# Delta rule: rounds 5 to 8 as 32x32 matmuls on the diagonal blocks, with TensorE's chunk loop unrolled

## The chip, the cores and the metric

The kernel runs on one core of a Trainium2 chip. The metric is the device time of one execution in microseconds (us), the median of several runs. A profile of one execution gives the time of each instruction on each engine: TensorE (PE, with its weight loads as PEld), VectorE (DVE), ScalarE (ACT), GpSimd (POOL) and SyncE (SP).

## What is computed

One inference step of a two-layer decoder trunk for 512 prompt tokens and 64 sample tokens. Layer 0 is a gated delta net; the part that matters here is its chunked recurrence:

```
def step(S, inp):
    qi, ki, vi, gi, bi = inp
    decay = jnp.exp(jnp.where(tril, diff, -jnp.inf))
    kb = ki * bi[..., None]
    lmat = jnp.where(strict, jnp.einsum('bhid,bhjd->bhij', kb, ki) * decay, 0.0)
    rhs = jnp.concatenate([vi * bi[..., None], kb * jnp.exp(gi)[..., None]], axis=-1)
    sol = lax.linalg.triangular_solve(lmat + eye, rhs, left_side=True, lower=True,
                                      unit_diagonal=True)
    ...
    return S, o
```

The kernel inverts `lmat + eye` by products. It takes chunks of 128 tokens. The part of `lmat` inside 16x16 diagonal blocks, with its sign turned, is E. Since E to the 16th power is zero, the inverse of (1 - E) is (1 + E)(1 + E^2)(1 + E^4)(1 + E^8); the kernel forms its transpose in PT. A second series of three factors then brings in the rest of `lmat` (rounds 9 to 13).

## The kernel before

Every engine has one hand-written instruction stream; semaphores connect them. The recurrence runs as `delta(groups, it, sample, done)` on each of TensorE, VectorE, ScalarE and GpSimd. `it` is the chunk: four prompt chunks (0 to 3) with two groups of four heads, group 0 in buffer `gA` (tile `f19372_8192_129`) and group 1 in `gB` (`f11180_8192_128`), then one sample chunk with group 0 alone. A buffer has 16 slots of 128x512 fp32, four heads (`u`) side by side; group g owns the four PSUM banks 4g to 4g+3.

A chunk has 16 rounds. In each, TensorE makes its products into PSUM and signals `gpe[g]`; VectorE, ScalarE or both take them to SBUF and signal `gdv[g]` and `gac[g]`. `R_DVE` and `R_ACT` list the rounds in which each of them has work; TensorE's round r waits for that of round r-1 (`before`). `turns` sets the order of the two groups on every engine: 3 of group 0, 2 of group 1, 4 of group 0, 3 of group 1 and so on. Below "6f" is round 6 of the first group and "5s" round 5 of the second.

Rounds 4 to 9: round 4 transposes E (to slot ET) and the attention matrix; VectorE copies ET and forms PT = 1 + ET in one more operation. Rounds 5, 6 and 7 square E and its transpose, rounds 6 to 8 multiply PT by the next power, and VectorE adds each product to PT. Round 9 uses PT (L907) and VectorE then makes NN, NTT and YY (L1526), ScalarE makes DI.

The chunks 1 to 3 run in a hardware loop (L976 on TensorE, with its like on the other engines). In them ScalarE also finishes the output of the chunk before in `behind(r)`: after round 7 of the last group come `out_factors` and `out_scaled` (L2005 to L2015), with two loads of activation tables. They stand in ScalarE's queue between its copy of round 7 and its copy of round 9. In the sample chunk TensorE has a piece of the output product, 12 fp32r matmuls (`out_piece`, L831), behind each round.

## Time and profile before

| | |
|---|---|
| median of 3 runs | 2075.39 us (2065.71 to 2081.07) |
| span of the profiled execution | 2074.4 us |
| PE busy | 1906.4 us, 92% |
| DVE, ACT, POOL busy | 1023.1, 660.0, 887.2 us |

The profiled span is that of one execution between its first and last instruction; it differs from the median of the runs by 1.0 us. Busy times of PE are those of matmul records, whose ends are modelled. A matmul of fp32 operands leaves two MATMUL records and two LDWEIGHTS records, an fp32 transpose one of each.

### The profile page before, as it was taken

How to read it: one execution, taken by the hardware profiler on the slowest of the kernel's cores; microseconds unless marked ns; L12 is line 12 of the kernel's file. 1: busy time of each engine (PE TensorE's matmuls, PEld its weight loads, DVE VectorE, ACT ScalarE, POOL GpSimd, SP SyncE). 2: the span in 40 equal slices, each digit the busy share in tenths (PEclk: the TensorE clock that was granted, in tenths of full speed). 3: DMA queues.
4: the chain of work that ended last, by engine and by line, in shares of the span. 5: the costliest groups of instructions: out<-in, count | busy, mean ns of one | idle time of the engine just before them, and what ended most of it. 6: DMA issues, size and time to landing. Idle time of an engine off the chain costs nothing.

```text
span 2074.4 us, 38392 instructions
## 1 busy us (share of the span) xinstructions
PE 1906.4 (92%) x14814; PEld 1778.0 (86%) x14814; DVE 1023.1 (49%) x1627; ACT 660.0 (32%) x1101; POOL 887.2 (43%) x753
## 2 busy tenths in 40 slices
PE   6999968777888999999999899888888999999998
PEld 4999958767886999999998899655557999999997
DVE  3887544565445552452446523565563353353352
ACT  4553323343341432222222121244443332222221
POOL 3445442244053654564558232000005754465465
PEclk9999999998998999999999999999999999999999
DMA  4222310000055422222312231586782423222221
GB/s 124 61 71 67 86 27 21 1 0 0 0 133 155 134 81 82 82 84 79 89 54 81 85 118 58 188 295 255 285 286 68 123 82 87 85 81 82 81 67 54
DMA packets 250353, 201.63 MB, mean 97 GB/s; under 512 B 7541, under 2 KB 230007, under 8 KB 250017
## 3 DMA queue, kind: packets, MB, share of 16 engines
q1 hardware_dynamic: 241092, 170.48, 27.5%
q10 hardware_dynamic: 9164, 29.80, 3.9%
q8 instruction: 67, 1.10, 0.2%
q14 instruction: 30, 0.25, 0.0%
HBM read 187.72 MB, written 12.53 MB: 97 GB/s over the span
## 4 chain that ended last, share of the span: by engine, by line
PE 76%; DVE 9%; ACT 4%; issue 4%; POOL 3%; DMA 2%; ACTq 2%; SPq 1%; DVEq 0%; POOLq 0%
PE PS L662 72%; DVE f L1293 4%; PE PS L665 4%; ACT f L1849 2%; DVE f L1396 1%; POOL f L2290 1%; ACT f L1852 1%; DVE f L1290 1%; POOL r L2300 1%; ACTq L2199 1%; ACTq L2197 1%; ACT L1849 1%; DMA f<-in_cache_k 1%; DMA f<-in_a_w_in 0%; POOL f L2306 0%
## 5 line engine op out<-in xcount | busy, mean ns | idle before, releaser
L662 PE MATMUL PS<-r,r 128*128 128x288 f32 (+2 forms) x9888 | 1324.2, 296 | 14.0 <-DVE r L1293 4.1
L662 PEld LDWEIGHTS PS<-r,r 128*128 128x128 f32 x9888 | 1308.3, 190 | 18.9 <-DVE r L1293 5.1
L1293 DVE TENSOR_TENSOR f<-PS,f 128x512 f32<-128x512 f32 (+10 forms) x463 | 227.5, 517 | 555.5 <-PE PS L662 531.0
L2443 POOL TENSOR_TENSOR r<-f,r 128x1024 fp32r<-128x1024 f32 x128 | 311.6, 2437 | 310.0 <-ACT r L1852 309.5
L1852 ACT ACTIVATE r<-f 128x1024 fp32r<-128x1024 f32 (+5 forms) x263 | 259.6, 998 | 494.4 <-PE PS L662 385.9
L662 PE MATMUL PS<-f,f 128*32 128x256 f32 (+14 forms) x2124 | 239.5, 376 | 40.0 <-POOL f L2290 12.9
L665 PE MATMUL PS<-f,f 128*128 128x128 f32 (+5 forms) x1226 | 177.3, 288 | 72.5 <-DVE f L1293 29.1
L1852 ACT ACTIVATE f<-PS 128x512 f32<-128x512 f32 (+3 forms) x230 | 125.0, 561 | 371.3 <-PE PS L665 197.6
L2290 POOL TENSOR_TENSOR f<-f,f 128x512 f32<-128x512 f32 (+1 forms) x155 | 144.6, 951 | 225.7 <-DVE f L1293 151.2
L665 PEld LDWEIGHTS PS<-f,f 128*128 128x128 f32 (+5 forms) x1226 | 140.4, 149 | 108.5 <-issue 49.6
L662 PEld LDWEIGHTS PS<-f,f 128*32 128x32 f32 (+4 forms) x2124 | 146.5, 145 | 99.8 <-issue 61.1
L662 PE MATMUL PS<-f 128*128 128x128 f32 x1504 | 195.5, 290 | 33.8 <-ACT f L1852 23.3
L2300 POOL TENSOR_TENSOR r<-f,r 128x1024 fp32r<-128x1024 f32 (+1 forms) x44 | 133.5, 3039 | 210.2 <-ACT r L1852 209.1
L662 PEld LDWEIGHTS PS<-f 128*128 128x128 f32 x1504 | 187.4, 204 | 40.1 <-ACT f L1852 23.5
L2290 POOL TENSOR_TENSOR f<-f 128x1 f32<-128x1 f32 (+4 forms) x140 | 103.6, 740 | 258.9 <-PE PS L662 196.3
L1290 DVE COPY f<-PS 128x512 f32<-128x512 f32 (+7 forms) x179 | 106.8, 601 | 182.5 <-PE PS L665 103.4
L1849 ACT ACTIVATE f<-f 128x512 f32 (+7 forms) x230 | 109.7, 500 | 271.0 <-DVE f L1638 176.2
L1293 DVE TENSOR_TENSOR f<-f,f 128x1 f32<-128x1 f32 (+6 forms) x99 | 93.6, 945 | 59.6 <-DMA f<-in_b_w_q 24.5
L1638 DVE SCALAR_TENSOR_TENSOR f<-f,f,f 128x592 f32<-128x592 f32 x88 | 118.6, 1348 | 3.1
L1293 DVE TENSOR_TENSOR f<-f,PS 128x64 f32<-128x64 f32 (+2 forms) x148 | 53.8, 414 | 110.9 <-POOL f L2290 108.9
L1396 DVE SCALAR_TENSOR_TENSOR f<-f,f,f 128x600 f32<-128x600 f32 x72 | 103.6, 1439 | 2.5
L2332 POOL TENSOR_TENSOR r<-f,r 128x1024 fp32r<-128x1024 f32 x24 | 59.9, 2497 | 103.9 <-ACT r L1852 103.9
(74 smaller groups left out, 707.8 us busy)
## 6 DMA issues: line engine op xcount, KB each, us to landing
f<-in_f_w_up SPq DMA_DIRECT2D x88, 512.0 KB, 3.9
f<-in_cache_k SPq DMA_DIRECT2D x64, 512.0 KB, 4.7
f<-in_cache_v ACTq DMA_DIRECT2D x56, 512.0 KB, 6.6
f<-in_a_w_in SPq DMA_DIRECT2D x32, 512.0 KB, 4.3
f<-in_f_w_down SPq DMA_DIRECT2D x32, 512.0 KB, 3.7
f<-in_a_w_out SPq DMA_DIRECT2D x16, 512.0 KB, 4.2
f<-in_w_kv SPq DMA_DIRECT2D x8, 1024.0 KB, 5.4
out<-f SPq DMA_DIRECT2D x13, 512.0 KB, 4.7
```

The lines of the kernel that those rows point to most:

```text
L662: return nc.tensor.matmul(out, lhsT, rhs, start=start, stop=stop)
L665: return nc.tensor.transpose(out, in_, ident[0:n, 0:n])
L1290: return V.tensor_copy(out, in_)
L1293: return V.tensor_tensor(out, a, b, op)
L1396: ins = V.scalar_tensor_tensor(cv[:, 0:m], pad[:, a:a + m], tp[:, w + a:w + a + 1], cv[:, 0:m], ALU.mult, ALU.add)
L1638: ins = V.scalar_tensor_tensor(cv[:, 0:m], pad[:, a:a + m], tp[:, w + a:w + a + 1], cv[:, 0:m], ALU.mult, ALU.add)
L1849: return A.activation(out, in_, func, **kw)
L1852: return A.activation(out, in_, ACT.Copy)
L2290: return G_.tensor_tensor(out, a, b, ALU.mult)
L2300: G_.tensor_tensor(w.lo2[n], w.raw2[n], w.hi_f[n], ALU.subtract).then_inc(w_lo, 1)
L2332: G_.tensor_tensor(inW.lo2[n], inW.raw2[n], inW.hi_f[n], ALU.subtract).then_inc(w_lo, 1)
L2443: G_.tensor_tensor(upW.lo2[n], upW.raw2[n], upW.hi_f[n], ALU.subtract).then_inc(w_lo, 1)
```

## The change

Rounds 5 to 8 are carried out on the four 32x32 diagonal blocks of each head's 128x128 matrix alone. For block m (partitions 32m to 32m+31) and head n, operands are 32x32 and the result goes to partitions 32n to 32n+31 of bank m, so each pair (m, n) uses another 32x32 part of TensorE's array. The three results of a block (transpose of E, E and PT, 32 columns each) stand side by side in PSUM and are taken out together, into the packed slot PK. The addition to PT is made by TensorE, with a product by the identity ahead of the product proper. Round 8's result is put on the diagonal blocks of slot PT, whose rest is zero from two memsets made once. The loop over chunks 1 to 3 on TensorE is unrolled; the other engines keep theirs.

```
-        R_DVE = [1, 3, 4, 5, 6, 7, 8, 9, 10, 11, 12, 14, 16]
-        R_ACT = [1, 2, 4, 5, 6, 7, 9, 10, 11, 13, 15]
+        R_DVE = [1, 3, 4, 5, 7, 8, 9, 10, 11, 12, 14, 16]
+        R_ACT = [1, 2, 4, 6, 8, 9, 10, 11, 13, 15]
+        X_ET, X_E, X_PT = (slice(32 * n, 32 * n + 32) for n in range(3))
+        def part(n):
+            return slice(32 * n, 32 * n + 32)
+        def pack(G):
+            return G[:, PK, 0:4 * 96].rearrange("p (b n) -> p b n", b=4)
...
@@ TensorE
-                    elif r == 5:
-                        for u in range(4):
-                            mm(bk(2, u), sl(ET, u), sl(EE, u))
-                        for u in range(4):
-                            last = mm(bk(3, u), sl(EE, u), sl(ET, u))
-                    elif r == 6:
...
-                            last = mm(bk(0, u), sl(E8, u), sl(PT, u))
+                    elif r in (5, 6, 7, 8):
+                        K = pack(G)
+                        for m in range(4):
+                            for n in range(4):
+                                one_ = ident[part(m), part(m)]
+                                if r == 5:
+                                    c = slice(n * P + 32 * m, n * P + 32 * m + 32)
+                                    e, et, pt = G[part(m), EE, c], G[part(m), ET, c], one_
+                                else:
+                                    e, et, pt = (K[part(m), n, x] for x in (X_E, X_ET, X_PT))
+                                out = PS[part(n), b[m], :]
+                                if r < 8:
+                                    mm(out[:, X_E], et, e)
+                                if r < 7:
+                                    mm(out[:, X_ET], e, et)
+                                mm(out[:, X_PT], one_, pt, True, False)
+                                last = mm(out[:, X_PT], e, pt, False, True)
...
-            with pe.Fori(1, NT) as i:
-                delta((0, 1), i, False, i + (-1))
+            for i in range(1, NT):
+                delta((0, 1), i, False, i - 1)
@@ VectorE
                     elif r == 4:
-                        link(copy(G[:, ET, :], b[1]))
-                        ins = tt(G4(PT), u4(b[1]), bu(ident, 4), ALU.add)
+                        ins = copy(G[:, ET, :], b[1])
                     elif r == 5:
-                        ins = copy(G[:, E2, :], b[2])
-                    elif r in (6, 7, 8):
-                        dve.wait_ge(gdv[g], len(R_DVE) * it + upto(R_DVE, r - 1))
-                        ins = tt(G[:, PT, :], b[0], G[:, PT, :], ALU.add)
+                        ins = copy(pack(G), banks[:, :, 0:96])
+                    elif r == 7:
+                        ins = copy(pack(G)[:, :, 32:96], banks[:, :, 32:96])
+                    elif r == 8:
+                        for n in range(2):
+                            ins = copy(u4(G[part(n), PT, :])[:, :, part(n)], banks[part(n), :, X_PT])
...
+            V.memset(gA[:, PT, :], 0.0)
+            V.memset(gB[:, PT, :], 0.0)
@@ ScalarE
-                    elif r == 5:
-                        ins = copy(G[:, E2T, :], b[3])
                     elif r == 6:
-                        link(copy(G[:, E4, :], b[1]))
-                        ins = copy(G[:, E4T, :], b[2])
-                    elif r == 7:
-                        ins = copy(G[:, E8, :], b[1])
+                        ins = copy(pack(G), banks[:, :, 0:96])
+                    elif r == 8:
+                        for n in range(2, 4):
+                            ins = copy(u4(G[part(n), PT, :])[:, :, part(n)], banks[part(n), :, X_PT])
```

TensorE's stream in the first chunk, from 5f to 9f, before the change (`f19372_8192_129` is the first group's buffer, `f11180_8192_128` the second's, `f6336_2706_56` the constants; a row ends with the number of matmuls):

```order
L662 MATMUL PS<-f19372_8192_129 128x128 x8
L665 MATMUL PS<-f6336_2706_56,f11180_8192_128 128x128 x8
L662 MATMUL PS<-f19372_8192_129 128x128 x12
L662 MATMUL PS<-f11180_8192_128 128x128 x8
L662 MATMUL PS<-f19372_8192_129 128x128 x8
L662 MATMUL PS<-f11180_8192_128 128x128 x12
L662 MATMUL PS<-f19372_8192_129 128x128 x4
```

These are 5f, 4s, 6f, 5s, 7f, 6s and 8f. In the changed kernel 5f begins so, in the same place:

```order
L671 MATMUL PS<-f19372_8192_129 32x32 x2
L671 MATMUL PS<-f6336_2706_56 32x32
L671 MATMUL PS<-f6336_2706_56,f19372_8192_129 32x32
L671 MATMUL PS<-f19372_8192_129 32x32 x2
```

The first four matmuls are those of one pair (m, n), on one 32x32 part of the array; the next four, of which two are seen, go to the next. Rounds 5 and 6 have 64 matmuls each, round 7 has 48 and round 8 has 32.

ScalarE's stream in the loop, from 6f on, before the change:

```order
L1852 ACTIVATE f19372_8192_129<-PS 128x512
L1852 ACTIVATE f11180_8192_128<-PS 128x512
L401 REGISTER_ALU
L1852 ACTIVATE f11180_8192_128<-PS 128x512 x2
L1849 ACT_TABLE_LOAD
L1849 ACTIVATE f10077_8_93<-f10077_8_93,f9106_1_60 128x8
```

The row ahead of the table load holds the end of 6s and the copy of 7s. Now:

```order
L1863 ACTIVATE f19372_8192_129<-PS 128x384
L1863 ACTIVATE f11180_8192_128<-PS 128x384
L2044 REGISTER_ALU
L1863 ACTIVATE f19372_8192_129<-PS 32x4x32 x2
L1860 ACT_TABLE_LOAD
```

The copies of 6f, 6s and 8f stand ahead of the table load; it no longer stands behind a copy of 7s.

VectorE's stream around 4f, before the change:

```order
L1290 COPY f19372_8192_129<-PS 128x512
L1293 TENSOR_TENSOR f19372_8192_129<-PS,f6336_2706_56 128x512
L1293 TENSOR_TENSOR f11180_8192_128<-f11180_8192_128,f9864_32_89 128x512
```

And now:

```order
L1297 COPY f19372_8192_129<-PS 128x512
L1300 TENSOR_TENSOR f11180_8192_128<-f11180_8192_128,f9864_32_89 128x512
```

The second operation of 4f is gone, and that of 3s follows the copy at once.

## Rows read from the trace of the kernel before

**Rows 1.** Chain of waits, shares of the span by engine and by line.
```profile
PE 76%; DVE 9%; ACT 4%; issue 4%; POOL 3%; DMA 2%; ACTq 2%; SPq 1%; DVEq 0%; POOLq 0%
```
**Rows 2.** Windows: chunks 1, 2, 3 (busy us, records, granted clock), then two stretches.
```profile
357.80:428.00 70.20, 55.70 (x430) 51.87 (x428) 40.83 (x61) 26.63 (x64) 21.20 (x25) 0.95 0.00 1
428.00:499.40 71.40, 56.20 (x429) 52.45 (x429) 39.44 (x61) 26.65 (x63) 21.20 (x25) 0.93 0.00 0
499.40:570.90 71.50, 57.24 (x428) 53.47 (x428) 38.94 (x61) 24.54 (x59) 21.00 (x23) 0.90 0.00 0
520.00:530.00 10.00, 9.99 (x90) 9.80 (x88) 4.15 (x6) 3.81 (x7) 0.00 (x0) 1.00 0.00 0
538.90:545.60 6.70, 6.05 (x31) 6.05 (x32) 0.69 (x1) 1.20 (x3) 0.00 (x0) 0.56 0.00 0
```
**Rows 3.** Timeline of PE in chunk 3: start, us, group, [idle before <-releaser].
```profile
519.07 1.10 PE L665 MATMUL PS<-f,f 128*128 128x128 f32 x8 [1.81 <-DVE f L1293]
520.01 9.99 PE L662 MATMUL PS<-f 128*128 128x128 f32 x88
530.51 3.81 PE L662 MATMUL PS<-f 128*128 128x128 f32 x32 [0.52 <-ACT f L1852]
534.16 0.60 PE L665 MATMUL PS<-f,f 128*128 128x128 f32 x4
534.59 1.06 PE L662 MATMUL PS<-f 128*128 128x128 f32 x8
539.55 1.86 PE L662 MATMUL PS<-f 128*128 128x128 f32 x7 [3.90 <-ACT f L1852]
```
**Rows 4.** Timeline of ACT in chunk 3, from the copy of 7s.
```profile
532.57 0.60 ACT L1852 ACTIVATE f<-PS 128x512 f32<-128x512 f32 x1 [2.20 <-PE PS L662]
533.18 1.28 ACT L1849 ACT_TABLE_LOAD   x1
...
538.92 0.57 ACT L1852 ACTIVATE f<-PS 128x512 f32<-128x512 f32 x1
```
**Rows 5.** Timeline of DVE in chunk 3, from the copy of 4f.
```profile
513.21 0.69 DVE L1290 COPY f<-PS 128x512 f32<-128x512 f32 x1 [2.06 <-PE PS L665]
513.94 0.69 DVE L1293 TENSOR_TENSOR f<-PS,f 128x512 f32<-128x512 f32 x1
516.87 2.14 DVE L1293 TENSOR_TENSOR f<-PS,f 128x512 f32<-128x512 f32 x3
520.21 0.69 DVE L1290 COPY f<-PS 128x512 f32<-128x512 f32 x1 [0.59 <-PE PS L665]
```
**Rows 6.** Windows of column-tiled matmuls: 64 moving columns, then 128.
```profile
1345.39:1345.60 0.21, 0.21 (x16) 0.21 (x16) 1.00 1.06 427
628.88:633.80 4.92, 4.92 (x178) 4.92 (x179) 1.00 0.78 213
```
**Rows 7.** Timeline of PE in chunk 0.
```profile
313.00 11.50 PE L662 MATMUL PS<-f 128*128 128x128 f32 x88
331.49 2.72 PE L662 MATMUL PS<-f 128*128 128x128 f32 x22 [1.34 <-DVE f L1529]
```
**Rows 8.** Timeline of PE in the sample chunk.
```profile
591.75 2.84 PE L662 MATMUL PS<-f 128*128 128x128 f32 x24
603.42 1.95 PE L662 MATMUL PS<-f 128*128 128x128 f32 x16
608.23 3.00 PE L662 MATMUL PS<-r,r 128*128 128x384 f32 x12 [2.43 <-POOL r L2300]
...
627.74 1.22 PE L662 MATMUL PS<-r,r 128*128 128x384 f32 x6
628.88 5.21 PE L662 MATMUL PS<-f,f 128*32 128x128 f32 x178
634.71 2.38 PE L662 MATMUL PS<-f,f 128*32 128x128 f32 x78 [0.61 <-issue]
```
**Rows 9.** The same stretch: POOL's timeline.
```profile
605.82 2.36 POOL L2300 TENSOR_TENSOR r<-f,r 128x1024 fp32r<-128x1024 f32 x1 [10.05 <-ACT r L1852]
```
**Rows 10.** Page, DMA queue of instructions: packets, MB, share of 16 engines.
```profile
q8 instruction: 67, 1.10, 0.2%
```

More of the change, by code:

```diff
@@ L58 @@
 TB = (0, 24, 48)
-DELTA_LINKS, DELTA_ACT, DELTA_POOL = 20, 7, 9
+DELTA_LINKS, DELTA_ACT, DELTA_POOL = 18, 5, 9
 C_ID, C_ONE, C_PROMPT, C_SAMPLE = 0, 128, 256, 768
@@ L430, in yoco_step @@
         (QS, KS, VS, DD, DA, DE, DR, KD, KHT, EE, RR, ATT, ET, PT, E2, E2T) = range(16)
-        KH, AM_, E4, E4T, E8, NN, NTT, DI, YY, N2, N2T, N4, TT, ZZ, TQ, VN, OO = (
-            KS, E2T, DD, DA, DE, DR, EE, ET, E2, E2T, DD, DA, DE, RR, ET, DR, EE)
+        KH, AM_, PK, NN, NTT, DI, YY, N2, N2T, N4, TT, ZZ, TQ, VN, OO = (
+            KS, E2T, E2, DR, EE, ET, E2, E2T, DD, DA, DE, RR, ET, DR, EE)
         GX = E2T
@@ L886, in delta @@
                             last = tr(bk(1, u), sl(EE, u))
-                    elif r == 5:
-                        for u in range(4):
-                            mm(bk(2, u), sl(ET, u), sl(EE, u))
-                        for u in range(4):
-                            last = mm(bk(3, u), sl(EE, u), sl(ET, u))
-                    elif r == 6:
-                        for u in range(4):
-                            mm(bk(0, u), sl(E2, u), sl(PT, u))
-                        for u in range(4):
-                            mm(bk(1, u), sl(E2T, u), sl(E2, u))
-                        for u in range(4):
-                            last = mm(bk(2, u), sl(E2, u), sl(E2T, u))
-                    elif r == 7:
-                        for u in range(4):
-                            mm(bk(0, u), sl(E4, u), sl(PT, u))
-                        for u in range(4):
-                            last = mm(bk(1, u), sl(E4T, u), sl(E4, u))
-                    elif r == 8:
-                        for u in range(4):
-                            last = mm(bk(0, u), sl(E8, u), sl(PT, u))
+                    elif r in (5, 6, 7, 8):
[15 more added lines that the diff above has]
+                                last = mm(out[:, X_PT], e, pt, False, True)
                     elif r == 9:
@@ L1485, in turn @@
                     b = [PS[:, 4 * g + n, :] for n in range(4)]
+                    banks = PS[:, 4 * g:4 * g + 4, :]
                     (gc, ge, rk, nbe, rqs, rqe) = gs[g]
@@ L2031, in turn @@
                     b = [PS[:, 4 * g + n, :] for n in range(4)]
+                    banks = PS[:, 4 * g:4 * g + 4, :]
                     act.wait_ge(gpe[g], ROUNDS * it + r)
@@ L2040, in turn @@
                         ins = copy(G[:, ATT, :], b[0])
-                    elif r == 5:
-                        ins = copy(G[:, E2T, :], b[3])
                     elif r == 6:
-                        link(copy(G[:, E4, :], b[1]))
-                        ins = copy(G[:, E4T, :], b[2])
-                    elif r == 7:
-                        ins = copy(G[:, E8, :], b[1])
+                        ins = copy(pack(G), banks[:, :, 0:96])
+                    elif r == 8:
+                        for n in range(2, 4):
+                            ins = copy(u4(G[part(n), PT, :])[:, :, part(n)], banks[part(n), :, X_PT])
                     elif r == 9:
```

## The prediction

> **What bounds the kernel now.** I read the chain of waits first: TensorE is 76% of it [rows 1], so the kernel is mostly a matmul stream, and only the stretch of the delta rule is touched here. The windows of that stretch show chunks of 70.2, 71.4 and 71.5 us in which PE has records for 55.7, 56.2 and 57.2 us [rows 2]: some 14 us of each chunk are waits, and the rest is PE work. The timeline tells which part is which. From 6f on, 88 matmul records run without a gap in 9.99 us; then come 7s with 9f (32 records), the four transposes of 9f and 8s, and then PE stands for 3.90 us until ScalarE lets 10f go [rows 3]. ScalarE's timeline shows why: the copy of 7s is followed by two table loads and the scaled output of the chunk before, and the copy of 9f stands behind them, at 538.92 [rows 4]. So 10f ends a chain of PE work (6f to 7s) and then ScalarE work. PE's wait ahead of 4s, 1.81 us, is VectorE's: its operations of 4f and 3s follow each other without a gap that matters [rows 3, 5].
>
> **What is removed.** Per group and chunk rounds 5 to 8 have 8 + 12 + 8 + 4 = 32 matmuls, 64 records. At 9.99 us for 88 that is 0.113 us a record, 7.2 us per group [rows 3]. There are nine such groups (4 chunks of two, one sample).
>
> **What is added.** 64 + 64 + 48 + 32 = 208 matmuls per group, 416 records of 32x32. No row shows this shape. The nearest are matmuls with 32 weight columns on four column parts of the array: 16 records of 64 moving columns in 0.21 us, 13 to 14 ns each, and 178 records of 128 columns in 4.92 us, 28 ns each [rows 6]. A full-width record of 128 columns takes 113 ns, so four parts work side by side there: one part needs about 112 ns for 128 columns and 56 for 64; I take 28 ns for 32. Bounds: four parts side by side give 28 / 4 = 7 ns a record; the row of 64 columns gives 14; no overlap at all gives 28. In those rows each part gets two records in a row, here eight in rounds 5 and 6, so it is open how far ahead PE looks. I take 10.5 ns, the middle of 7 and 14, since the shape is next to that row and smaller. A group then has 4.4 us in place of 7.2; rounds 5 and 6 take 1.34 us each, round 7 takes 1.01, round 8 takes 0.67.
>
> A switch between full-width and tiled records is seen once: six records of 384 columns in 1.22 us, 0.35 us each from start to end and so 0.174 apart, the last starting at about 628.61; the first tiled one starts at 628.88 [rows 8]. That is 0.27, or 0.09 more than the spacing. The Trainium skill, "TensorEngine Tiling (Array Packing)", section Tiling Modes, says that a change of tiling mode drains TensorE; the trace agrees in sign, and its 0.09 is small.
>
> **The copies.** A VectorE operation on 128x512 from PSUM takes 0.69 us and one of ScalarE 0.60 [rows 5, 4]. For 384 columns I scale to 0.55 and 0.50, for 256 to 0.45, and the two copies of 128 columns on 32 partitions to 0.55 together (an estimate from the same rows, with a fixed part of about 0.15). From the last record's start to a copy's start pass about 0.35 us: the eight transposes of 4s start at 519.07, the last 0.79 us later, and the copy begins at 520.21 [rows 3, 5]. Nothing of this shows where the other group's matmuls cover it.
>
> **The sum for one chunk of the loop.** Before, from 6f at 520.01 to 10f at 539.55: 19.5 us [rows 3]. After, with time 0 at 6f: 6f to 1.34, 5s to 2.7, 7f to 3.7 (it needs ScalarE's copy of 6f, done at 2.2), 6s to 5.05, 8f to 5.7. The two copies of 8f start at 6.0 and end at 6.6. ScalarE's tail comes right behind them, for it no longer stands behind a copy of 7s. From the end of the copy of 7s to the start of that of 9f are 538.92 - 533.17 = 5.75 us [rows 4], so the copy of 9f ends at 6.6 + 5.75 + 0.6 = 12.95 and 10f starts at 13.0. PE needs 1.0 for 7s, 2.2 for 9f and 0.7 for 8s, so it is done by 9.7 and stands 3.3 us: the wait on ScalarE stays, and comes 6.5 us earlier. It is the product of PE saved in front of ScalarE's tail, and of the tail starting one turn earlier. The operation dropped from 4f is worth another 0.7, since VectorE's row runs on to 4s without a gap [rows 5]. Together 7.2 us, three times: **21.6**.
>
> **Chunk 0** has no tail. Before, from 6f at 313.0 to 10f at 331.49, which VectorE's three operations of 9f release [rows 7]: 18.4 us, of which about 1.5 is that its 88 records took 11.50 us and not 9.99. After: 8f to 5.7, 7s to 6.7, 9f to 8.9, then 0.3 + 2.1 of VectorE: 11.4. I count 5.5 and 0.7 for 4f: **6.2**.
>
> **The sample chunk** has one group and the output product behind each round, which covers the copies. PE loses 2.8 us in rounds 5 to 8. It then stands 2.43 us for a GpSimd operation that follows ScalarE's weights, and these follow the tail [rows 8, 9]. The tail now waits only for the copy of 6 and not of 7, some 5 us earlier, so this wait mostly goes too: between 2.8 and 5.3, I take **4.5**. In return TensorE's round 9 now needs a ScalarE copy of round 8 behind the tail; round 7, round 8 and three output pieces (about 8 us) cover it.
>
> **Costs.** Each chunk has three stretches of small matmuls between large ones, six switches, and the sample eight: 32. At 0.08 us (bounds 0 and 0.27) 2.5. Two memsets of 128x512 once, at most 0.69 each as the rows of that size [rows 5]: 1.0. Unrolling removes a branch that no row shows as a wait: 0, unless code runs short (below).
>
> Sum: 2074.4 - 21.6 - 6.2 - 4.5 + 3.5 = 2045.6 us of span, and 1.0 more to the median: **2047 us**. With 7 ns a record each chunk's 544 records before 10f save 1.9 us more, and so on: 2038. With 14 ns: 2055. That is this case's own range.
>
> **Rivals.**
> (a) *Little overlap, or instructions come late.* If the eight records of one part fill what PE can look at, two parts overlap at best: about 18 ns a record, 4.1 us more per chunk. The same size comes from code supply: the kernel had 67 instruction packets [rows 10], and the new one has far more: a matmul of fp32 is four instructions (two records of each kind), so nine groups of 208 matmuls written out are 7,488 against 640 for the five groups of 32 that stood in the code before, and two chunks more of the rest. They are drawn in bursts. For it speaks one gap of 0.61 us inside 256 like records, released by nothing, in the densest burst of the trace [rows 8]; against it, that it is one. Result: 2074.4 - 9.3 - 1.4 - 3 + 3.5 = 2064, 2065 with the rest. No change that can be told. Chance 0.22.
> (b) *The clock falls.* Around PE's wait at 10f the granted clock is 0.56 of full, that is mostly the lower of its two levels, 1.2 GHz, after a stretch of idle time [rows 2]; in the 88-record stretch it is 1.00. If small matmuls leave the array idle enough to be taken so, their records cost 21 ns: about 5.7 more per chunk, 2072 to 2075. Chance 0.10.
> (c) *Slower.* Records follow each other at 28 ns, because the parts are not worked side by side when each gets its whole set first. Then 6f to 8f takes 544 x 0.028 = 15.2 us in place of 5.7, 10f comes 9.5 later than in my sum and 3 us later than before in each chunk: +7; chunk 0 is +5, the sample about +1, the costs +3.5: 2091 of span, 2092. It decides from about 21 ns a record on, where the sum is nothing. For it: no row has eight records in a row on one part. Against it: in [rows 6] two records in a row for one part did not keep the others from running. Chance 0.18.
> The Trainium skill, "TensorE: Matmul & The Clock Gate", section "Wait — 56ns, not 53.3ns?", has a floor of about 25 ns from start to start for small matmuls; by it this rival would hold at 25 ns. The trace has 13 to 14 ns for records on different parts [rows 6], so the floor can at most bind within one part.
>
> **How the numbers follow.** Forecast 0.50, (a) 0.22, (b) 0.10, (c) 0.18. The measurement tells about 1% (20 us) from no change. Faster by over 1% means under 2055: nearly all of the forecast's chance, 0.48. Slower by over 1% means over 2096: the upper part of (c) with lost clock, 0.10. The rest, 0.42, is within. The range takes in the forecast's lower bound and (c): 2036 to 2092.
>
> **What would show it.** Right: 6f to 8f in 5.5 to 6.5 us at 10 ns a record; ScalarE's table load directly behind the copies of 8f; PE waiting about 3 us on ScalarE for 10f; chunks of about 64 us; 4s about 0.7 earlier behind VectorE. Wrong: starts of small records 25 ns or more apart, idle time of PE inside the sets marked as issue, a clock at half in them, or a copy of PSUM that takes as long as before. The forecast fails most likely at the time per record.

## The result, and the profile after

The changed kernel takes 2094.93 us (median; 2092.49 to 2099.25) where the kernel before took 2076.35 in the same comparison: a ratio of 1.0103, 95% interval 1.008 to 1.0125. The forecast was 2047 us, its range 2036 to 2092. The profiled executions have spans of 2097.4 and 2074.4 us, 23.0 apart. The time per record of the small matmuls was forecast at 10.5 ns; in the longest stretch it is 27.

The first fence is the page: the chain of waits by engine, the granted clock in 40 slices, and the queue that brings instructions. The chain reads as in [rows 1], with TensorE at 78%. The clock has eights and sevens in slices 6 to 14, most of them in the stretch of the chunks, where the same row of the kernel before has two eights (slices 10 and 13); and there are 98 instruction packets where there were 67 [rows 10].

```profile
PE 78%; DVE 9%; ACT 3%; issue 3%; POOL 2%; DMA 2%; ACTq 1%; SPq 1%; DVEq 0%; POOLq 0%
PEclk9999987788798899999999999999999999999998
q8 instruction: 98, 1.61, 0.3%
```

The second is a table of windows of the changed kernel, with the columns of [rows 2] (stretch, us, then busy us and count of PE, PEld, DVE, ACT and POOL, granted clock, DMA): chunks 2 and 3; then in chunk 3 round 5 of the first group; the stretch from the start of 6f to the end of 7s; a piece of it; and 6f to 10f. The last row is the same stretch, 6f to 10f, of the kernel before.

```profile
443.20:518.00 74.80, 63.21 (x1133) 59.29 (x1133) 35.48 (x59) 24.04 (x61) 21.12 (x26) 0.82 0.01 2
518.00:592.80 74.80, 63.26 (x1132) 59.15 (x1132) 35.71 (x59) 21.92 (x57) 21.00 (x24) 0.82 0.01 2
533.20:535.80 2.60, 2.60 (x129) 2.57 (x128) 2.53 (x3) 0.00 (x0) 2.52 (x4) 1.00 0.00 0
538.35:555.75 17.40, 16.86 (x641) 16.68 (x640) 2.23 (x5) 4.54 (x8) 0.00 (x0) 0.52 0.01 4
539.30:545.30 6.00, 6.00 (x208) 6.00 (x205) 0.00 (x0) 0.49 (x1) 0.00 (x0) 0.50 0.01 3
538.35:562.40 24.05, 22.05 (x726) 21.53 (x725) 4.80 (x10) 8.86 (x21) 0.00 (x0) 0.57 0.01 3
```

```profile
520.00:539.55 19.55, 15.13 (x134) 14.78 (x133) 8.21 (x12) 10.88 (x22) 0.00 (x0) 0.96 0.00 0
```

Chunks 2 and 3 take 74.8 us each against 71.4 and 71.5 [rows 2]. By the starts of the chunks in the two timelines the 23.0 us are: 4.0 ahead of chunk 0, 6.9, 4.3, 3.4 and 3.3 in chunks 0 to 3, -0.4 in the sample chunk and what follows up to the feed-forward part, 1.5 behind it. The 4.0 us are not the change's: they arise in the first 82 us, where the first loads come in and nothing of the change has run yet, and in the profiles of the runs below chunk 0 starts anywhere from 287.1 to 297.3 us. Between the medians there are 18.6 us. In chunk 3, 6f to 10f went from 19.55 to 24.05 us, and the rest of the chunk got 1.2 us shorter. A set of 128 small records at full clock takes 2.6 us, 20 ns a record. From 6f to the end of 7s 640 records take 17.4 us, 27 ns each; the clock is at its lower level, 1.2 GHz, in nearly all of it, and in the piece with no idle time at all, 208 records take 6.00 us, 28.8 ns each.

ScalarE did what the prediction said. Its timeline in chunk 3 (compare [rows 4]) has the first table load right behind the copies of 8f. TensorE's row for 10f (compare [rows 3]) names VectorE as the releaser, where the prediction had ScalarE:

```profile
552.73 0.55 ACT L1863 ACTIVATE f<-PS 32x128 f32<-32x128 f32 x2 [0.22 <-PE PS L671]
553.29 1.28 ACT L1860 ACT_TABLE_LOAD   x1
560.19 0.60 ACT L1863 ACTIVATE f<-PS 128x512 f32<-128x512 f32 x1 [1.07 <-PE PS L674]
```

```profile
562.39 0.82 PE L671 MATMUL PS<-f 128*128 128x128 f32 x5 [1.46 <-DVE f L1538]
```

The copy of 9f starts at 560.19 after 1.07 us of idle time: ScalarE now waits for TensorE. The view of waits says the same for two chunks (line waited for, us in total, times, longest): before, from 428.0 to 570.9, then after, from 443.2 to 592.8.

```profile
PE PS L662 <- ACT f L1852: 14.3, 8, 3.9
```

```profile
PE PS L671 <- ACT f L1863: 5.5, 4, 2.1
PE PS L671 <- DVE f L1538: 3.8, 4, 1.5
PE PS L671 <- issue: 3.1, 6, 0.6
```

So 8.8 us of waits for ScalarE went from the two chunks. TensorE's busy time in them rose by 13.0 us, from 113.4 to 126.5, which is more.

### The profile page after: what moved, and what is told of

The parts are those of the page before. It is cut to its first block, busy times and chain, and to the rows that moved or that the text cites. A ratio compares the mean times of both kernels' runs of the same rounds, so it can differ in the third digit from the quotient of the medians.

```text
span 2097.4 us, 44585 instructions
## 1 busy us (share of the span) xinstructions
PE 1940.9 (93%) x17982; PEld 1807.9 (86%) x17982; DVE 1006.9 (48%) x1620; ACT 648.1 (31%) x1092; POOL 888.1 (42%) x753
## 3 DMA queue, kind: packets, MB, share of 16 engines
q8 instruction: 98, 1.61, 0.3%
## 4 chain that ended last, share of the span: by engine, by line
PE 78%; DVE 9%; ACT 3%; issue 3%; POOL 2%; DMA 2%; ACTq 1%; SPq 1%; DVEq 0%; POOLq 0%
PE PS L671 74%; DVE f L1300 4%; PE PS L674 4%; ACT f L1860 2%; DVE f L1403 1%; DVE f L1297 1%; ACT f L1863 1%; POOL r L2310 1%; ACTq L2209 1%; DMA f<-in_cache_k 1%; POOL f L2300 1%; DMA f<-in_a_w_in 1%; ACTq L2207 1%; DMA f<-in_f_conv_w 0%; POOL f L2316 0%
## 5 line engine op out<-in xcount | busy, mean ns | idle before, releaser
L671 PE MATMUL PS<-r,r 128*128 128x288 f32 (+2 forms) x9888 | 1327.2, 296 | 11.5 <-DVE r L1300 4.0
L1300 DVE TENSOR_TENSOR f<-PS,f 128x512 f32<-128x512 f32 (+9 forms) x427 | 202.7, 502 | 528.8 <-PE PS L671 504.4
L671 PE MATMUL PS<-f,f 32*32 32x32 f32 (+14 forms) x3276 | 327.4, 322 | 42.1 <-POOL f L2300 11.5
L671 PEld LDWEIGHTS PS<-f,f 32*32 32x32 f32 (+5 forms) x3276 | 222.8, 141 | 106.4 <-issue 68.5
L671 PE MATMUL PS<-f 32*32 32x32 f32 (+1 forms) x3520 | 223.5, 246 | 26.9 <-ACT f L1863 9.9
L671 PEld LDWEIGHTS PS<-f 32*32 32x32 f32 (+1 forms) x3520 | 213.3, 155 | 33.1 <-ACT f L1863 11.6
L1863 ACT ACTIVATE f<-PS 128x512 f32<-128x512 f32 (+7 forms) x221 | 112.6, 528 | 402.5 <-PE PS L674 222.9
L1297 DVE COPY f<-PS 128x512 f32<-128x512 f32 (+9 forms) x206 | 114.4, 559 | 247.8 <-PE PS L671 136.6
```

The source lines that it names most:

```text
L671: return nc.tensor.matmul(out, lhsT, rhs, start=start, stop=stop)
L1297: return V.tensor_copy(out, in_)
L1300: return V.tensor_tensor(out, a, b, op)
L1863: return A.activation(out, in_, ACT.Copy)
```

## The experiments

Three things can make a small record slow: the order (all matmuls of one part of the array in a row), the supply of instructions, and the clock. The runs take away order and supply by themselves and measure all three in a kernel of their own (m1_small); the clock by itself could not be taken away. Ratios are to the kernel before, with 95% intervals.

### Unrolling alone: u1_unroll

```
-            with pe.Fori(1, NT) as i:
-                delta((0, 1), i, False, i + (-1))
+            for i in range(1, NT):
+                delta((0, 1), i, False, i - 1)
```

This is the kernel before with that edit alone. 

> The kernel before with TensorE's chunk loop unrolled and nothing else. If unrolling costs nothing by itself: 2070 to 2080 us, chunks of 70 to 71.5 us as before. If straight code starves PE: gaps of 0.4 to 0.6 us without a releaser in the chunks, 0.5 to 2 us more per chunk and 2 to 6 us more in all. If the loop's register arithmetic was on the path: up to 3 us less.

Measured: 2074.9 us, 1.0002 (0.9981 to 1.0022). Unrolling costs nothing while the matmuls are full width: 128 of their records take 14.5 us at 0.113 us each, and code comes in time.

### The order: i1_inter and i2_swap

i1_inter is the changed kernel with its small matmuls issued kind by kind: one matmul for each of the 16 parts, then the next kind.

```
-                        for m in range(4):
-                            for n in range(4):
+                        for kind in range(4):
+                            for m in range(4):
+                                for n in range(4):
...
```

> The changed kernel with the matmuls of rounds 5 to 8 issued kind by kind: one product for all 16 parts of the array, then the next product, so that neighbours in the stream are on different parts. Same matmuls, same copies. Theory 1 (PE looks only some 2 to 3 records ahead, so eight records in a row on one part leave the others idle): at the full clock a set of 128 records falls from 2.54 us (20 ns a record) to about 1 us (7 to 9 ns), the long block from 6f to 7s from 16 to 17 us to 6 to 8 us, chunks from 74.5 us to 63 to 67 us, the kernel to 2050 to 2065 us. Theory 2 (a floor from start to start of small matmuls, or a rate of code supply, near 20 ns): nothing changes, 2090 to 2098 us. If the lower clock comes from small matmuls as such, the sets stay at half clock and 128 records take about 2 us there; chunks then 66 to 69 us.

Measured: 2083.87 us, 1.0043 (1.0029 to 1.0056). Windows of chunk 3 in its trace, a set of round 5 and then 6f to the end of 7s:

```profile
524.50:525.80 1.30, 1.30 (x130) 1.16 (x128) 1.27 (x2) 0.00 (x0) 1.30 (x1) 1.00 0.00 0
529.65:544.45 14.80, 7.28 (x642) 6.77 (x640) 2.24 (x5) 4.32 (x8) 0.00 (x0) 0.53 0.02 4
```

TensorE's timeline at the four starts inside that stretch:

```profile
533.85 0.36 PE L671 MATMUL PS<-f,f 32*32 32x32 f32 x20 [1.74 <-issue]
...
537.30 0.35 PE L671 MATMUL PS<-f 32*32 32x32 f32 x17 [1.93 <-issue]
...
540.76 0.30 PE L671 MATMUL PS<-f,f 32*32 32x32 f32 x7 [1.92 <-issue]
...
544.21 0.29 PE L671 MATMUL PS<-f 32*32 32x32 f32 x6 [1.93 <-issue]
```

The waits put down to "issue" in two chunks, 436.8 to 584.1 (3.1 us in the changed kernel):

```profile
PE PS L671 <- issue: 18.4, 12, 2.5
```

A set of 128 records now takes 1.16 us of weight loads, 9 ns each, where it took 2.57: the order was costly. The set is what the first theory said; the kernel, which was to take 2050 to 2065 us, is not. Four stops of 1.7 to 1.9 us that nothing releases have come in, with starts at 533.85, 537.30, 540.76 and 544.21. They are 3.45 us apart, and 128 records, that is 256 instructions, lie between two of them. An instruction packet is 1.61 MB / 98 = 16.4 KB. TensorE is fed at about 27 ns a record. In this stretch its busy time fell from 16.86 to 7.28 us, by 9.6, and 7.0 of them went into idle time.

i2_swap is the changed kernel with its two loops over m and n exchanged, so that a part's neighbour in time lies in another row of parts. 

> The changed kernel with the two loops over blocks m and heads n exchanged: still four (three, two) matmuls in a row on one part, but the next part lies in another row group and the same column group, where before it lay in another column group and the same row group. If only the number of records in a row on one part counts, the set of 128 stays at 2.54 us at full clock (20 ns) and the kernel at 2090 to 2098 us. If parts of one row group share the path of their weights or moving data, this one is faster, 10 to 15 ns a record; if parts of one column group share the way out to PSUM, it is slower, up to 28 ns and 2110 us.

Measured: 2084.62 us, 1.006 (1.004 to 1.0079). Its windows: a stretch of chunk 1 at full clock; then the set of 6s in chunk 1, at half clock, and the stretch from 6f to the end of 7s around it:

```profile
378.30:382.40 4.10, 4.10 (x205) 4.03 (x204) 0.69 (x1) 1.09 (x2) 0.09 (x1) 1.00 0.01 4
387.26:391.03 3.77, 3.77 (x137) 3.77 (x133) 0.42 (x1) 0.00 (x0) 0.00 (x0) 0.50 0.02 4
378.35:395.60 17.25, 15.32 (x641) 14.95 (x640) 2.24 (x5) 4.97 (x8) 0.04 (x1) 0.64 0.02 5
```

And the set of 6s in chunk 3 of the changed kernel:

```profile
547.86:551.62 3.76, 3.76 (x137) 3.76 (x133) 0.42 (x1) 0.00 (x0) 0.00 (x0) 0.50 0.02 4
```

At full clock it is 20 ns a record as before, and at half clock a set of 128 takes 3.77 us, 29.5 ns a record, in both kernels (the window counts 137, since records of the neighbours reach into it). Which part comes next makes no difference; how many records in a row a part gets does. In this chunk the clock stayed up for the first 4.8 us of the stretch, and the stretch still took 17.25 us: 1.9 us of it are idle. So with this order a higher clock alone didn't shorten it. The 10 us that i2_swap is faster than the changed kernel are thus not explained by the time of a record; two of its three loop chunks have a higher granted clock (0.88 in chunk 1, against 0.82), and why is not shown.

### Is it code? l1_loop, g1_add, g2_addloop

l1_loop is i1_inter with the loop kept:

```
-            for i in range(1, NT):
-                delta((0, 1), i, False, i - 1)
+            with pe.Fori(1, NT) as i:
+                delta((0, 1), i, False, i + (-1))
...
+                        if not isinstance(it, int):
+                            mm(bk(0, 3), ident, ident)
```

> The i1_inter kernel (small matmuls issued kind by kind over the 16 parts) with the loop over chunks 1 to 3 kept as a loop, as in the kernel before. Ahead of each of the rounds 5 to 8 in the loop stands one extra 128x128 matmul into unused columns of the group's first bank, which takes over the waits on the loop counter; it costs 0.11 us of PE and changes no output. Theory of code supply (i1_inter's sets of 128 records take 1.09 us and are followed by stops of 1.7 to 2.5 us after every 256 instructions): if the body stays in reach from one pass to the next, as that of the kernel before does, the stops are gone in the loop, a chunk of 73.6 us on average becomes 62 to 65 us, the clock stays up in the sets, and the time is 2050 to 2060 us. The body has some 2,270 instructions where the one before had about 860; if it does not stay, the stops and the instruction packets remain and the time is 2083 to 2090. Theory of the clock (the small matmuls themselves bring the clock down and everything follows from that): no change from i1_inter, 2080 to 2088, with the granted clock in chunks 1 to 3 still near 0.82.

Measured: 2083.82 us, 1.0047 (1.0033 to 1.0061). In the two chunks from 437.0 to 585.1 its waits on "issue" and then its instruction packets are:

```profile
PE PS L671 <- issue: 14.6, 10, 2.3
```

```profile
q8 instruction: 21, 0.34, 1.0%
```

The body of 1,148 records, 2,296 instructions, is not kept: it is fetched again in every pass, and the run says nothing on the clock. It was hoped to take 2050 to 2060 us, with 2083 to 2090 if the body isn't kept.

g1_add has fewer instructions. Its addition takes the P^T of the mirrored block, since part and bank change places in each round, so the output isn't the reference's; the amount of work is what a right version would have.

```
-                        for kind in range(4):
+                        for kind in {5: (0, 1, 2, 3), 6: (0, 4), 7: (0, 3), 8: (2, 3)}[r]:
...
+                                    else:
+                                        last = mm(out[:, 0:64], e, K[part(m), n, 0:64])
```

> The i1_inter kernel with fewer small matmuls: 10 a part in place of 13 (round 6 multiplies e by pt and et in one matmul of 64 columns, and the product with the identity that adds P^T in rounds 6 and 7 is replaced by an addition of 128 elements a partition on VectorE, which also takes round 6's copies from ScalarE). The stretch from 6f to the end of 7s has 448 small records in place of 640. Code supply (one block of 256 instructions in 3.7 us, 29 ns a record): the stretch loses 192 x 0.029 = 5.6 us in each chunk of two groups, less what other waits give back, so 2084 - 4 x 4.5 - 2 = 2064 (2060 to 2072). Clock alone: the records cost 10.4 ns at half clock, so 192 of them are 2.0 us a chunk, and less than that on the path: 2078 to 2083.

Measured: 2059.34 us, 0.9924 (0.9898 to 0.995), just below the 2060 to 2072 of code supply. The window of 6f to the end of 7s, and the waits on "issue" of two chunks (432.3 to 570.8):

```profile
519.85:530.40 10.55, 5.56 (x449) 4.79 (x448) 3.55 (x10) 2.90 (x6) 0.00 (x0) 0.73 0.02 5
```

```profile
PE PS L671 <- issue: 10.5, 9, 2.1
```

192 records fewer make the stretch 14.80 - 10.55 = 4.25 us shorter, 22 ns a record, although a record spread over the parts takes 10.6 ns at half clock (m1_small, below). That is nearer the price of supply, 27 ns, than that of the matmul. It is not a clean measure, since VectorE took over copies and the granted clock is 0.73 here and 0.53 there.

g2_addloop is g1_add with the loop kept. 

> g1_add with the loop over chunks 1 to 3 kept as a loop (as l1_loop). The body has some 1,900 instructions. Code supply: if the body stays in reach, chunks 1 to 3 run without stops, 61 to 65 us each, and the time is 2045 to 2055; if not, it is as g1_add. Clock alone: as g1_add, 2078 to 2083.

It took 2061.9 us, 0.9931 (0.9903 to 0.9958), as g1_add: its body of 956 records, 1,912 instructions, is not kept either. In its chunks 2 and 3 TensorE still stands 7.4 us for "issue", and 16 instruction packets come.

### Supply, order and clock measured alone: m1_small

```
+            warm()
+            spread(16)
+            warm()
+            with pe.Fori(0, 4) as i:
+                spread(4)
+            warm()
+            with pe.Fori(0, 4) as i:
+                in_a_row()
...
```

Then the same with loops of `spread(16)` and `spread(24)`; `spread(k)` is k matmuls for each part, part after part, and `in_a_row` four for one part before the next. 

> The kernel before, with a measurement put ahead of its first PE instruction: 32x32 matmuls of the identity (32 columns, fp32, four instructions and two records each) over the 16 parts of the array, with nothing to wait for, in five stretches with 8 full-width matmuls of 256 columns ahead of each. (1) 256 matmuls written out, part after part (512 records, 1,024 instructions); (2) 64 matmuls in a loop of 4 passes; (3) the same loop with 4 matmuls in a row on each part, as round 5 has them; (4) 256 matmuls in a loop of 4; (5) 384 in a loop of 4. Theory (code supply of one block of 256 instructions in 3.5 to 4 us, and a look-ahead of 2 to 3 records): (1) 27 to 29 ns a record with a stop of about 2 us after every 128 records; (2) 8.6 to 10.5 ns a record and no stops after the first pass; (3) 20 ns a record at full clock, 20 to 27 at half; (4) as (1) in the first pass and as (2) behind it, since the body of the chunk loop before, some 860 instructions, is fetched once; (5) open: a body of some 1,900 instructions was fetched in every pass (g2_addloop). Rival, the clock or the matmuls themselves bring the stops: (1) and (2) read alike. The rest of the program only starts later, by the 60 to 110 us that this takes less what the first loads cover.

The first fence is the waits from 9 to 30 us, in the matmuls written out. The second is windows: the first 208 records written out; the loop of 64 matmuls behind its first pass; `in_a_row` whole, then its part at full clock and its part at half clock; the loop of 256 matmuls behind its first fetch; and the loop of 384 behind its first fetch.

```profile
PE PS L662 <- issue: 13.9, 3, 7.3
```

```profile
9.14:10.94 1.80, 1.80 (x208) 1.78 (x208) 0.00 (x0) 0.00 (x0) 0.00 (x0) 1.00 1.13 250
36.70:40.70 4.00, 3.75 (x384) 3.52 (x384) 0.00 (x0) 0.00 (x0) 0.00 (x0) 1.00 0.02 4
46.10:58.90 12.80, 12.80 (x513) 12.77 (x512) 0.00 (x0) 0.00 (x0) 0.00 (x0) 0.71 0.00 1
46.10:51.50 5.40, 5.40 (x268) 5.37 (x268) 0.00 (x0) 0.00 (x0) 0.00 (x0) 1.00 0.01 3
51.60:58.90 7.30, 7.30 (x250) 7.30 (x244) 0.00 (x0) 0.00 (x0) 0.00 (x0) 0.50 0.00 0
75.60:93.20 17.60, 17.37 (x1636) 16.96 (x1636) 0.00 (x0) 0.00 (x0) 0.00 (x0) 0.50 0.00 1
113.73:139.45 25.72, 25.56 (x2422) 25.11 (x2421) 0.00 (x0) 0.00 (x0) 0.00 (x0) 0.50 0.00 1
```

Written out, 512 records have three stops that sum to 13.9 us, the first of 7.3 (the program's first loads run at 250 GB/s and more then). In a loop, the same matmuls run 1,636 and 2,422 records long with no stop, at 10.6 ns and at half clock. So the stops are code supply, and a body of 1,536 instructions is kept. In a row on one part, with code at hand, a record takes 5.40 us / 268 = 20 ns at full clock and 7.30 us / 250 = 29 ns at half, the same as in the sets of the changed kernel. And the clock fell in the middle of that stretch though TensorE was never idle in it (12.80 of 12.80 us): small matmuls can bring the clock down by themselves. The kernel's total, 2204.46 us, is 130 us above the one before; I had expected 60 to 110 at most, with less time at half clock and shorter first stops.

### The clock: c1_fill

```
...
+                            if kind < 3:
+                                mm(PS[:, b[0], 128:512], ident, C[:, 0:384])
...
```

> The i1_inter kernel with work added: nine 128x384 matmuls per group (0.64 us each, four instructions) into unused columns of the group's first bank, one ahead of each run of 16 small matmuls but the last kind's. That is 5.8 us of PE a group, 52 us in all. It changes no output. Code supply: in 6f to 7s the 14 added matmuls (9 us) fall into the stops (11 to 13 us of 17 to 18), the stretch stays at 18 to 20 us, and the time is 2084 to 2098, with a granted clock above 0.9 in chunks 1 to 3 if it is the stops that bring the clock down. Clock as the cause of the loss: the clock stays up and the kernel is faster than i1_inter by the half-clock share, to 2070. Neither (stops come from something that added work does not cover): the work adds up, 2120 to 2136.

Measured: 2086.42 us, 1.0062 (1.0034 to 1.009). Windows of chunk 2 and of 6f to the end of 7s in it, and the waits on "issue" in two chunks (431.2 to 579.2):

```profile
431.20:504.50 73.30, 62.88 (x1168) 48.72 (x1169) 35.59 (x59) 24.03 (x61) 21.17 (x26) 0.98 0.01 2
451.50:470.85 19.35, 18.48 (x670) 9.94 (x668) 2.23 (x5) 4.91 (x8) 0.00 (x0) 1.00 0.02 4
```

```profile
PE PS L671 <- issue: 2.8, 5, 0.8
```

Work of some 50 us was added, and the time is that of i1_inter within 3 us. The waits on "issue" fell from 18.4 to 2.8 us: the added matmuls stand where the stops stood. The stretch still grew by 4.55 us (19.35 against 14.80), since an added matmul takes 0.84 us from its start to the next small one (457.40 to 458.24) and not 0.64, and the chunk is about as long as before (73.3 us), since the clock is up (0.98) in the full-width rounds behind it. Supply and clock together cost about what was added, and this run doesn't part them. m1_small shows that each is there without the other, not what each costs in this kernel.

### All three taken away: g6_loop3, g6_unroll3, g7_rowloop

g6_loop3 leaves round 5 at full width, folds the addition into the weights (e + I), and so has 7 small matmuls a part where the changed kernel has 13. The loop is kept, with a body of 793 records, 1,586 instructions. VectorE takes all results of rounds 6 to 8, and the three kernels of this section also have the edit of t1_relax (next section).

```
-                    elif r in (5, 6, 7, 8):
+                    elif r == 5:
+                        for u in range(4):
+                            mm(bk(2, u), sl(ET, u), sl(EE, u))
+                        for u in range(4):
+                            last = mm(bk(3, u), sl(EE, u), sl(ET, u))
+                    elif r in (6, 7, 8):
...
+                        for kind in {6: (0, 1, 2, 3), 7: (0, 4), 8: (4,)}[r]:
...
+                                    else:
+                                        last = mm(out[:, X_PT], ie, pt)
```

> Small matmuls in rounds 6 to 8 alone, with round 5 full width as in the kernel before, and the loop over chunks 1 to 3 kept. Round 6 has 4 small matmuls a part, round 7 two and round 8 one (VectorE writes e + I, so the product with the identity goes), 7 in place of 13; kind by kind over the parts; all of 6 to 8 is evicted by VectorE and round 10 doesn't wait for ScalarE's round 9. The loop body has some 1,590 PE instructions; m1_small kept a body of 1,536 from pass to pass and g2_addloop did not keep one of some 1,900. Code supply: if this body is kept, chunks 2 and 3 have no stops inside the small matmuls and few instruction packets. From 6f to 10f I then count 12 to 13 us against 19.5 in the kernel before (PE 3.6 us of small records at 8.6 ns, 1.8 us of 5s, VectorE's turns between), chunks of 62 to 65 us, and 2035 to 2050 in all. If it is not kept: as g6_unroll3.

> g6_loop3 with the loop over chunks written out: the same work, nothing of it fetched twice from the same place. Code supply: 6f to 7s holds some 900 instructions, 3.5 blocks of 3.5 to 4 us, 12 to 14 us in place of 7; chunks 2 and 3 are 3 to 6 us longer than in g6_loop3, with stops of 1 to 2.5 us inside the small matmuls, and the time is 8 to 16 us above g6_loop3. Rival (the loop makes no difference, as for the kernel before, where u1_unroll read the same): within 4 us of g6_loop3.

Measured: g6_loop3 2052.62 us, 0.988 (0.986 to 0.99); g6_unroll3 2064.1 us, 0.9948 (0.9928 to 0.9968). Windows of g6_loop3: chunk 2, a set of round 6, and 6f to 10f; and its DMA queues from 429.1 to 555.7, chunks 2 and 3:

```profile
429.10:491.50 62.40, 49.56 (x793) 44.88 (x793) 40.04 (x71) 23.21 (x57) 21.20 (x25) 0.97 0.00 0
449.70:450.90 1.20, 1.20 (x129) 1.18 (x128) 1.17 (x2) 0.51 (x1) 0.00 (x0) 1.00 0.00 0
449.70:462.50 12.80, 10.75 (x495) 9.57 (x494) 7.74 (x19) 7.33 (x16) 0.00 (x0) 1.00 0.00 0
```

```profile
q1 hardware_dynamic: 182, 0.09, 0.4%
q14 instruction: 1, 0.01, 0.0%
```

Of g6_unroll3, windows of chunk 2 and of 6f to 10f in chunk 3, then packets and the waits on "issue" in chunks 2 and 3 (429.8 to 568.6):

```profile
429.80:498.00 68.20, 51.94 (x780) 47.13 (x781) 39.19 (x71) 23.20 (x57) 21.15 (x26) 0.90 0.01 2
518.35:535.20 16.85, 11.26 (x487) 10.05 (x485) 7.75 (x19) 7.42 (x16) 0.00 (x0) 0.90 0.02 4
```

```profile
q8 instruction: 12, 0.20, 0.6%
```

```profile
PE PS L672 <- issue: 7.8, 9, 1.7
```

The same matmuls in the same order, once from kept code (no q8 packet in two chunks) and once fetched (12 packets, 7.8 us of stops): 11.5 us apart, though the loop has an extra full-width matmul per small round. 6f to 10f takes 12.8 us, in the range of 12 to 13 that was worked out for it, and chunk 2 takes 62.4, in the range of 62 to 65. The total is 3 us above the range of 2035 to 2050: chunk 1, the first pass of the loop, takes 68.2 us, as long as one of g6_unroll3. The Trainium skill, "Runtime: NRT & Kernel Launch", section "Instruction fetch mechanics", gives TensorE a store of 2,048 instructions filled in blocks of 256. The runs agree on the block, 256 instructions between stops. Bodies of 1,536 and 1,586 were kept, and one of 2,296 was not; one of 1,912, which is below 2,048, wasn't kept either, so how much of the store a loop can use stays open. The section also calls the crossing of a block mostly hidden, and gives the stall behind a taken branch as a reason why kernels prefer full unrolling; for this kernel the measured 11.5 us go the other way.

g7_rowloop is g6_loop3 in the order of the changed kernel, with the same body.

```
-                        for kind in {6: (0, 1, 2, 3), 7: (0, 4), 8: (4,)}[r]:
-                            for y in range(4):
-                                for z in range(4):
+                        for y in range(4):
+                            for z in range(4):
+                                for kind in {6: (0, 1, 2, 3), 7: (0, 4), 8: (4,)}[r]:
```

> g6_loop3 (code kept from pass to pass) with its small matmuls issued part after part, all of one part in a row, as the changed kernel has them: 8 records in a row on a part in round 6, 4 in round 7, 2 in round 8. Same instructions, same body length. Theory of look-ahead: at full clock a set of round 6 takes 2.5 us in place of 1.1 (20 ns a record in place of 8.6), round 7 some 0.7 in place of 0.6, round 8 as before; the two sets of round 6 lie on the path, so that chunks 2 and 3 are 2 to 4 us longer than in g6_loop3 and the time is 2060 to 2068. Rival, the order costs nothing of its own and the changed kernel was slow by code supply and clock alone: sets of round 6 at 8.6 to 10 ns a record, and within 3 us of g6_loop3.

Measured: 2073.61 us, 0.9992 (0.9971 to 1.0014). Chunk 2, and the sets of 6f and 6s in it:

```profile
436.60:507.90 71.30, 58.91 (x792) 54.44 (x792) 39.63 (x71) 23.22 (x57) 21.19 (x25) 0.88 0.00 0
457.20:461.25 4.05, 4.05 (x130) 4.00 (x128) 1.32 (x2) 0.53 (x1) 0.00 (x0) 0.53 0.00 0
466.05:468.70 2.65, 2.65 (x130) 2.60 (x128) 0.23 (x2) 2.44 (x4) 0.00 (x0) 1.00 0.00 0
```

The order alone costs 21 us, the whole gain of g6_loop3. I had expected 8 to 16. The set of 6s, at full clock, takes 2.65 us, near the 2.5 forecast, where g6_loop3 has 1.2. What is more is clock: in 6f it falls 0.2 us behind the first small record (457.43), the set takes 4.05 us, and the chunk has 0.88 granted where that of g6_loop3 has 0.97. TensorE's wait ahead of 4s, just before, is there in both kernels (2.2 and 2.6 us), so why the clock falls in the one and not in the other isn't shown.

### ScalarE's tail alone: t1_relax, and g4_fold

```
-                        if r in rounds:
+                        if r in rounds and not (r == 9 and s is gac[g]):
```

This is the kernel before with that edit alone. 

> The kernel before with one wait moved: TensorE's round 10 no longer waits for ScalarE's copy of round 9 (its bank is next written and the copied tile next read in round 11 or later, and round 11 waits for ScalarE's round 10, which comes behind it). In the kernel before PE stands 3.90 us for that copy in chunk 3, at half clock. Theory: the wait now falls on 11f, after 10f and 9s (24 matmuls, about 3.9 us at half clock) have run, so each of chunks 1 to 3 loses 3 to 5 us: 2074 - 12 = 2062 (2058 to 2066). Rival: ScalarE's order alone sets the end of 11f's input (the copy of 10f is behind the same tail), so that only the work of 10f moves, and the time is 2068 to 2072.

Measured: 2060.15 us, 0.9934 (0.9915 to 0.9953). TensorE's row for 10f in chunk 3, and the window of chunk 2:

```profile
529.94 0.38 PE L662 MATMUL PS<-f 128*128 128x128 f32 x1 [1.34 <-DVE f L1529]
```

```profile
425.70:492.00 66.30, 53.94 (x429) 50.20 (x429) 39.15 (x61) 26.52 (x63) 21.18 (x25) 0.97 0.00 0
```

The wait of 3.90 us [rows 3] is 1.34 us, on VectorE, and chunk 2 loses 5.1 us. One condition in one line gives 15 us, about half of what the small matmuls were to give.

g4_fold unites i1_inter, the folded addition and this edit, unrolled. 

> As g1_add in the count of small matmuls (10 a part), but by another way: VectorE also writes e + I (128 elements a partition) in rounds 5 to 7, and rounds 6 to 8 multiply P^T by that, so that the product with the identity goes; rounds 5 to 7 are evicted by VectorE, and round 10 doesn't wait for ScalarE's round 9 (as in t1_relax). 6f to 7s has 480 small records in place of 640 (448 in g1_add). Code supply: 32 records x 0.027 = 0.9 us a chunk above g1_add, less up to 1 us for the wait: 2057 to 2065. Against: VectorE has three operations more a group of about 0.25 us, and all of round 6: if its turns end up on the path ahead of the next round, up to 2070.

Measured: 2062.93 us, 0.9954 (0.9931 to 0.9976). It is in its range, and no better than t1_relax. Its code is fetched, as that of g6_unroll3.

## Why the prediction was wrong, step by step

- **What bounds a chunk: right.** The wait for 10f was ScalarE's tail. With the copy of 7s gone, the tail starts right behind the copies of 8f, as written, and t1_relax shows by another way that the wait is worth some 5 us a chunk.
- **Time per small record: the step that failed.** "I take 10.5 ns, the middle of 7 and 14." I wrote "it is open how far ahead PE looks" and then set the value from a row in which each part has two records in a row [rows 6]. What counts is that number and the clock. At full clock it was 20 ns in rounds 5 and 6 (eight records in a row on a part), 16 in round 7 (six) and 10.5 in round 8 (four); at half clock 29.5, 22 and 13. Spread over the parts a record does take 9 ns. The values for rounds 7 and 8 at full clock are from the sample chunk:

```profile
621.38:622.92 1.54, 1.54 (x97) 1.54 (x96) 0.00 (x0) 1.54 (x6) 0.00 (x0) 1.00 0.00 0
625.32:625.99 0.67, 0.67 (x65) 0.67 (x64) 0.00 (x0) 0.00 (x0) 0.67 (x1) 1.00 0.00 0
```

- **6f to 10f.** The sum had 13.0 us and it is 24.05. The small records of 6f to 7s take 17.4 in place of 6.7 (10.7 of the 11), 9f behind them runs at half clock, and 10f waits 1.46 us for VectorE. That wait is not late ScalarE: its copy of 9f too had to wait for TensorE. With three such chunks and chunk 0 (317.3 to 340.8, 23.5 us against the 11.4 forecast) this is 45 of the 52 us between the forecast 2045.6 and the 2097.4 of span.
- **Rival (a)** named the order, with 18 ns, and code supply. The order at full clock is nearly as it said, 20 ns. Supply is real, a block of 256 instructions in 3.45 us, 27 ns a record, but in the changed kernel it hardly shows: of the 17.4 us only 0.5 are a wait on "issue", because at half clock and in this order the records are slower than the supply. It binds where the order (i1_inter) or the clock (chunk 1 of i2_swap) leaves the records faster than that. The gap of 0.61 us in [rows 8] was most likely its mark: an instruction packet lands 1.5 us before TensorE goes on, as at the first stop of i1_inter, and in the changed kernel TensorE stands 2.1 us in the same matmuls.
- **Rival (b)**, the clock, is real too: 0.82 in chunks 1 to 3 against 0.90 to 0.95 [rows 2]. It was priced at 21 ns a record, twice the 10.5; together with the order of (a) it is 29.5. It was put down to idle time of the array, and m1_small shows it without idle time of TensorE.
- **Rival (c)** had the time nearly right, 2092 against 2094.93, with 28 ns a record, and that is luck. Its mechanism is parts that are not worked side by side at all, 28 ns at full clock; there it is 20, and what brings it to 27 to 29.5 is the lower clock. Taking away the order leaves supply (27 ns), which is why i1_inter gained only 11 us.
- **The copies: right.** 0.49 us for ScalarE's 384 columns against 0.50, 0.55 for the two of 32x128 against 0.55.
- **The operation dropped from 4f: partly.** 0.7 us a chunk were counted. From the copy of 4f to the first transpose of 4s it is 5.56 us against 6.18 in chunk 2 and 5.81 against 5.86 in chunk 3, where the two operations of 3s behind it took 2.97 us in place of 2.30.
- **Unrolling at nothing "unless code runs short": right by its condition.** u1_unroll shows the nothing; g6_loop3 against g6_unroll3 the shortage.
- **The sample chunk: wrong.** 4.5 us were forecast. Up to the product of 128x32 tiles at its end the chunk got 0.9 us shorter (55.99 us against 56.94), and the longer stop in that product takes this back. The wait for GpSimd did go, but the sets take 2.6, 2.6, 1.5 and 0.7 us, 7.4 in all against the 7.2 of full width, so nothing was saved in them.
- **The memsets** cost nothing in place of 1.0 us: they take 0.48 us each and lie in a wait of TensorE for GpSimd, 9.9 us in both kernels.

Open stays how much of the 17.4 us each of order, clock and supply would be alone, since in the changed kernel they cover each other; what makes the clock fall at one set and not at another; and why i2_swap is faster than the changed kernel.

## What to carry to other kernels

Before small matmuls replace large ones, count instructions per microsecond: here TensorE is fed one block of 256 instructions in 3.45 us, and a loop whose body it can keep (up to 1,586 instructions were, 1,912 were not) is the way out. Issue tiled matmuls so that neighbours in time use different parts of the array, and keep stretches of them short between full-width work, for the clock. And look first whether the wait can be moved: one relaxed semaphore gave 0.7%, and small matmuls in an unrolled loop gave 0.5% with that edit in it, so nothing of their own; with order and loop in place it was 1.2%, again with that edit. No run has them without it.

## What the runs showed of the hardware

- A 32x32x32 fp32 record takes 8.7 ns when the 16 parts take turns (208 in 1.80 us), and 10.5, 16 and 20 ns when one part gets 4, 6 and 8 in a row; at half clock 10.6, and 13, 22 and 29.5. The Trainium skill, "TensorE: Matmul & The Clock Gate", section "Wait — 56ns, not 53.3ns?", has a floor of about 25 ns from start to start; the 1,636 records at 10.6 ns in m1_small are against it across parts.
- TensorE's stops for code stand as "issue" in the waits, 128 records apart in the small matmuls, up to 2.5 us each in i1_inter; there 18 instruction packets come in the two chunks from 436.8 to 584.1, one for about 256 instructions.
- TensorE's clock went to its lower level during 12.8 us of small matmuls without idle time, and was at it through 25.7 us of them in a loop, while 128x384 matmuls between them kept 0.98 granted.
